# Where the sum over the feature blocks is made in four layer norms: eight accumulated products on TensorE, or one reduce on VectorE and one product

## The chip, the cores and the metric

One core of a Trainium2 chip runs the whole program. The metric is the device time of one execution in microseconds (us), and lower is better. The kernel before has a median of 3300.89 us over 3 runs (3300.62 to 3302.03).

## The reference, cut to what matters

The reference is a two-layer transformer trunk with two kinds of attention in each layer, a SwiGLU feed-forward block, and a layer norm behind the attention and behind the feed-forward block of each layer, so four norms in all. Only the norm matters here:

```python
def layer_norm(x, g, b):
    xf = x.astype(jnp.float32)
    mu = jnp.mean(xf, -1, keepdims=True)
    var = jnp.mean(jnp.square(xf - mu), -1, keepdims=True)
    y = (xf - mu) * lax.rsqrt(var + LN_EPS) * g.astype(jnp.float32) + b.astype(jnp.float32)
    return y.astype(x.dtype)
```

The mean runs over the 1024 features. There are 1056 tokens (1024 of the prompt and 32 of the sample).

## The kernel before

The residual stream is held feature-major: `Y` is a tensor of 128 partitions, `KB` = 8 blocks and `T` = 1056 tokens in float32, and feature k*128 + p of token t is `Y[p, k, t]`. A mean over the features is thus a sum over the 8 blocks and over the 128 partitions. TensorE makes both at once: `mean_w` is a 128x128 matrix that holds 1/1024 everywhere, and eight products with the eight blocks accumulate in one PSUM bank, after which every partition of the bank holds the mean.

The tokens are cut in three chunks of `CH` = 352. Each norm (LN0, LN1, LN2 and LN3) is a phase between two barriers: `before` makes each engine wait until TensorE, VectorE and ScalarE have all finished the phase before. Inside a norm the order on every engine is written out by hand:

- TensorE (`layer_norm` of the PE program) goes through `LN_MM`: mean of chunk 0, mean of chunk 1, variance of chunk 0, mean of chunk 2, variance of chunk 1, variance of chunk 2. Each is eight products of 128x352, and it raises `ln_mm` at the end. A variance reads the squares in `xf` and waits for `ln_sq`.
- VectorE: `centred(c)` waits for the mean and writes `yc = Y - mean` for the whole chunk (8 x 352 = 2816 elements in each partition). `normed(c)` waits for the deviation, takes the reciprocal of `sd`, and multiplies `yc` by it. `low(c)` makes the low half `Xl` of the split output, and `next_residual(c)` scales it into `Y`. The order is centred 0, centred 1, normed 0, centred 2, normed 1, low 0, normed 2, low 1, two residuals, low 2.
- ScalarE: `square(c)` squares `yc` into `xf`, `deviation(c)` writes the square root of the variance to `sd`, `affine(c)` applies gain and offset in eight instructions of 128x352, `rounded(c)` makes the high half `Xh`. The order is square 0, square 1, deviation 0, square 2, affine 0, deviation 1, rounded 0, affine 1, deviation 2, rounded 1, affine 2, rounded 2.

Products with a float32 `mean_w` appear in the profile as two TensorE instructions each, so a group of eight products is 16 rows there. The phases around the norms are the even attention layer (EV), the feed-forward blocks F0 and F1 (long dense TensorE loops), and the odd layer; LN3 is followed by 72 transposes that bring the output to token-major form.

Of the kernel before, what the change touches and what calls it, by code (L numbers as in the profile page):

```python
# [22 lines left out]
ALU = mybir.AluOpType  # L23
# [5 lines left out]
KB = D_MODEL // P  # L29
CH = T // 3  # L30
# [105 lines left out]
def add(*parts):  # L136
    out = {}
    for p in parts:
        for k, v in p.items():
# [2 lines left out]


LN_MM = {("mean", 0): 1, ("mean", 1): 2, ("var", 0): 3, ("mean", 2): 4, ("var", 1): 5, ("var", 2): 6}
LN_PART = dict(ln_mm=6, ln_yc=3, ln_sq=3, ln_sd=3, ln_rs=3, ln_xn=3, ln_x=24, ln_xh=3, ln_done=6)
FFN_PART = dict(units=6, jobs=12 + 3 * KB, dve_ev=3 * KB, gate=6, hid=6, hidh=6, hidl=6)
N_IDX = len(INDEX_TILES)
D0_PART = dict(units=3, jobs=9, act_ev=9, tgroups=len(TM_ALL) + 1, stores=32, scores=4 * N_IDX,
               relu=4 * N_IDX, acc=4 * N_IDX, dve=N_IDX - 1)
# [92 lines left out]
def mixer_phases(group):  # L242
    return [(name, STAGES[name][0], add(*stage_parts(name))) for name in MIXERS[group]]


PHASES = [("SETUP", 1, SETUP_PART), ("EV", 1, EV_PART), ("LN0", 1, LN_PART), ("F0", GROUPS, FFN_PART),
          ("LN1", 1, LN_PART), ("D0", 1, D0_PART), *mixer_phases("C"), *mixer_phases("D"),
          ("LN2", 1, LN_PART), ("F1", GROUPS, FFN_PART), ("LN3", 1, LN_PART)]
COUNT = {name: c for name, _, c in PHASES}
# [79 lines left out]
def build(nc, io):  # L329
    ctx = ExitStack()  # L330
    with ctx:
        def sb(name, shape, dt=F32, stack=ctx):
            return stack.enter_context(nc.sbuf_tensor(name, shape, dt))

        def sem(name):
            return ctx.enter_context(nc.semaphore(name))
# [8 lines left out]
        mean_w = sb("mean_w", [P, P])  # L345
# [82 lines left out]
        Y = sb("Y", [P, KB, T])  # L428
# [18 lines left out]
        with ExitStack() as s:  # L447
            yc = sb("yc", [P, KB, T], stack=s)
            xf = sb("xf", [P, KB, T], stack=s)
            sd = sb("sd", [P, T], stack=s)  # L450
# [8 lines left out]
        ps = ctx.enter_context(nc.psum_tensor("ps", [P, 8, 512], F32))  # L459

        def score_bank(m):
            return ps[:, 3 + 2 * m:5 + 2 * m, :].rearrange("p a b -> p (a b)")
# [7 lines left out]

        names = ["w_split", "d_done", "act_ev", "dve_ev", "t_done", "t_ev", "scores", "soft",
                 "ot_done", "low", "cache_hi", "negmax", "exps", "probs", "pv", "onorm", "oth", "otl", "bias_ld", "bias_ok", "rms",
                 "onfin", "dve", "pool", "sinkexp", "relu", "acc", "select", "ln_mm", "ln_yc", "ln_sq",
                 "ln_sd", "ln_rs", "ln_xn", "ln_x", "ln_xh", "ln_done", "gate", "hid", "hidh", "hidl",
                 "cache", "stores", "phase", "const_ld", "vec_ld", "rep_st", "setup_v", "setup_a", "setup_t",
                 "setup_p", "setup_xh", "out_ev", "out_st", "ki_ld",
# [4 lines left out]
        S = {n: sem(n) for n in names}  # L481
# [78 lines left out]
        def before(phase, engine, e):  # L560

            e.wait_ge(S["phase"], 3 * PHASE_NO[phase])
# [502 lines left out]
        def _(pe):  # L1065
# [191 lines left out]
            def end_phase():  # L1257
                pe.drain().then_inc(S["phase"], 1)  # L1258
# [194 lines left out]
            def layer_norm(phase):  # L1453
                before(phase, "pe", pe)
                at = At(phase)
                for what, c in LN_MM:
                    cs = slice(c * CH, (c + 1) * CH)
                    if what == "var":
                        pe.wait_ge(S["ln_sq"], at("ln_sq", c + 1))
                    src, bank = (Y, 2 * c) if what == "mean" else (xf, 2 * c + 1)  # L1460
                    for k in range(KB):
                        mm = pe.matmul(ps[:, bank, 0:CH], mean_w[:, :], src[:, k, cs], start=(k == 0), stop=(k == KB - 1))  # L1462
                    mm.then_inc(S["ln_mm"], 1)
                if phase != "LN3":

                    pe.wait_ge(S["ln_done"], at("ln_done", 6))
                    end_phase()

            def ffn(l):
# [36 lines left out]
                end_phase()  # L1506

            layer_norm("LN0")
            ffn(0)
            layer_norm("LN1")  # L1510


            before("D0", "pe", pe)
            at = At("D0")
# [12 lines left out]
            for n, t in enumerate(INDEX_TILES):  # L1527
                nq, q0, k0, nk, _, _ = tile_spec("D", t)
                for h in range(4):
# [4 lines left out]
                    for a in range(0, nk, 512):  # L1534
                        w = min(512, nk - a)
                        mm = pe.matmul(score_bank(h % 2)[0:nq, a:a + w], QI[hs, h // 2, q0:q0 + nq],  # L1536
                                       KI[hs, k0 + a:k0 + a + w], start=True, stop=True)
# [3 lines left out]
            mixers("C")  # L1541
            mixers("D")
            layer_norm("LN2")
            ffn(1)
            layer_norm("LN3")

            at = At("LN3")
            for t in range(NT + 1):
# [3 lines left out]
                for half in range(2):  # L1552
# [3 lines left out]
                    bank = ps[:, 6 + n % 2, :].rearrange("p (j c) -> p j c", j=4)  # L1556
# [451 lines left out]
        def _(dve):  # L2008
# [208 lines left out]
            def end_phase():  # L2217
                dve.drain().then_inc(S["phase"], 1)
# [163 lines left out]
            def layer_norm(phase, n, last=False):  # L2382
                before(phase, "dve", dve)
                at = At(phase)
                cs = [slice(c * CH, (c + 1) * CH) for c in range(3)]

                def all_blocks(row):
                    return row.rearrange("p (a t) -> p a t", a=1).to_broadcast([P, KB, CH])

                def centred(c):  # L2390
                    dve.wait_ge(S["ln_mm"], at("ln_mm", LN_MM["mean", c]))
                    dve.tensor_tensor(yc[:, :, cs[c]], Y[:, :, cs[c]], all_blocks(ps[:, 2 * c, 0:CH]), ALU.subtract).then_inc(S["ln_yc"], 1)

                def normed(c):
                    dve.wait_ge(S["ln_sd"], at("ln_sd", c + 1))
                    dve.reciprocal(sd[:, cs[c]], sd[:, cs[c]]).then_inc(S["ln_rs"], 1)
                    dve.wait_ge(S["ln_rs"], at("ln_rs", c + 1))
                    dve.tensor_tensor(yc[:, :, cs[c]], yc[:, :, cs[c]], all_blocks(sd[:, cs[c]]), ALU.mult).then_inc(S["ln_xn"], 1)  # L2398

                def low(c):  # L2400
                    if not last:
                        dve.wait_ge(S["ln_xh"], at("ln_xh", c + 1))
                        dve.tensor_tensor(Xl[:, :, cs[c]], xf[:, :, cs[c]], Xh[:, :, cs[c]].bitcast(F32), ALU.subtract)\
                            .then_inc(S["ln_done"], 1)

                def next_residual(c):
                    if not last:

                        dve.tensor_scalar(Y[:, :, cs[c]], xf[:, :, cs[c]], ALPHA, None, ALU.mult).then_inc(S["ln_done"], 1)

                centred(0)
                centred(1)
                normed(0)
                centred(2)
                normed(1)
                low(0)
                normed(2)
                low(1)
                next_residual(0)
                next_residual(1)  # L2420
                low(2)
                if not last:
                    end_phase()

            def ffn(l):
# [16 lines left out]
                end_phase()  # L2442

            layer_norm("LN0", 0)
            ffn(0)
            layer_norm("LN1", 1)


            before("D0", "dve", dve)
            at = At("D0")  # L2450
# [8 lines left out]
            for n, t in enumerate(INDEX_TILES):  # L2459
                nq, _, _, nk, _, _ = tile_spec("D", t)  # L2460
                acc = acc_s[0:nq, MASK_AT[t]:MASK_AT[t] + nk]
# [16 lines left out]
            mixers("C")  # L2478
            mixers("D")
            layer_norm("LN2", 2)  # L2480
            ffn(1)
            layer_norm("LN3", 3, last=True)
# [44 lines left out]
```

## Time and profile before

| | |
|---|---|
| median of 3 runs | 3300.89 us |
| the profiled execution, its own time | 3302.91 us |
| its span, first to last instruction | 3301.1 us |
| TensorE matmul busy | 2986.4 us (90%) |
| VectorE busy | 1441.7 us (44%) |
| ScalarE busy | 954.0 us (29%) |
| GpSimd busy | 769.2 us (23%) |
| mean granted TensorE clock | 0.928 |
| start of LN0, LN1, LN2, LN3 on TensorE | 675.28, 1503.21, 2400.28, 3229.27 us |

The span is what the trace covers, and 1.8 us of the execution's own time lies outside it. The granted clock is a share of the full 2.4 GHz, so 0.50 is 1.2 GHz. A stretch in which it reads between the two levels holds a change from one to the other.

### The profile page before, as it was taken

The page shows a single profiled execution, that of the slowest core. Times are in us where ns is not written, and L with a number is a line of the kernel's source. Part 1 is how long each engine was busy: PE and PEld are TensorE (multiplying, and loading weights), DVE is VectorE, ACT ScalarE, POOL GpSimd, SP SyncE. Part 2 cuts the span into 40 slices and gives each one's busy share as a digit, 9 for nine tenths or more (in the row PEclk, how much of TensorE's full clock was granted, in tenths as well). Part 3 has the DMA queues.
Part 4 walks back from the last instruction along what each step waited for, and adds up shares of the span by engine and source line. Part 5 has one row for each costly group of instructions (what it writes and reads, how often), then busy time and mean ns, then how long its engine had stood idle before and what let it go on. Part 6 is the DMA issues. An engine that isn't in the chain of part 4 may idle for free.

```text
span 3301.1 us, 47856 instructions
## 1 busy us (share of the span) xinstructions
PE 2986.4 (90%) x18006; PEld 2781.6 (84%) x18097; DVE 1441.7 (44%) x3446; ACT 954.0 (29%) x2265; POOL 769.2 (23%) x403
## 2 busy tenths in 40 slices
PE   7999999969999999996966676899969999999996
PEld 6999998949999999994655555788849999999994
DVE  3667434142223322235298888444552233222233
ACT  3778666041111011114321222354441110011114
POOL 2000002313333343331011111112013333433330
PEclk9999999989999999998766766899989999999998
DMA  5221213101111111110000010001001111111101
GB/s 141 60 74 58 64 59 109 38 20 44 46 44 44 38 51 44 44 44 5 10 18 17 18 30 1 27 20 34 8 20 45 44 44 44 44 52 44 44 25 53
DMA packets 209699, 138.00 MB, mean 42 GB/s; under 512 B 28082, under 2 KB 189554, under 8 KB 209586
## 3 DMA queue, kind: packets, MB, share of 16 engines
q1 hardware_dynamic: 208930, 136.27, 13.9%
q8 instruction: 68, 1.11, 0.1%
q10 hardware_dynamic: 656, 0.26, 0.0%
q14 instruction: 45, 0.37, 0.0%
HBM read 116.77 MB, written 19.71 MB: 41 GB/s over the span
## 4 chain that ended last, share of the span: by engine, by line
PE 78%; DVE 14%; ACT 6%; issue 2%; DMA 0%; POOL 0%; DVEq 0%; ACTq 0%; PEldq 0%; POOLq 0%
PE ps L1073 21%; PE ps L1075 20%; PE ps L1074 20%; DVE sel_mask L2039 5%; PE ps L1185 3%; PE ps L1364 3%; ACT xf L1912 2%; PE ps L1343 1%; DVE Y L2209 1%; PE ps L1462 1%; PE ps L1536 1%; PE ps L1097 1%; DVE yc L2398 1%; PE ps L1331 1%; PE ps L1332 1%
## 5 line engine op out<-in xcount | busy, mean ns | idle before, releaser
L1073 PE MATMUL ps<-Xh,w_hi 128*128 128x352 f32 (+3 forms) x3216 | 1056.4, 328 | 87.3 <-PEq L1258 77.5
L1074 PE MATMUL ps<-Xl,w_hi 128*128 128x352 f32 (+3 forms) x3216 | 1039.1, 323 | 0.0
L1075 PE MATMUL ps<-Xh,w_lo 128*128 128x352 f32 (+3 forms) x3216 | 1038.6, 323 | 0.0
L904 POOL TENSOR_TENSOR w_hi<-w_raw,zero 128x1024 fp32r<-128x1024 f32 x154 | 290.6, 1887 | 1850.3 <-PE ps L1075 1175.8
L1073 PEld LDWEIGHTS ps<-Xh,w_hi 128*128 128x128 f32 (+1 forms) x3216 | 608.8, 189 | 93.6 <-issue 56.2
L1074 PEld LDWEIGHTS ps<-Xl,w_hi 128*128 128x128 f32 (+1 forms) x3216 | 609.5, 190 | 1.0
L1075 PEld LDWEIGHTS ps<-Xh,w_lo 128*128 128x128 f32 (+1 forms) x3216 | 607.4, 189 | 0.5
L2434 DVE TENSOR_TENSOR hid_f<-ps,gate_s 128x352 f32<-128x352 f32 x132 | 69.3, 525 | 813.9 <-PE ps L1075 813.9
L906 POOL TENSOR_TENSOR w_lo<-w_raw,w_hi 128x1024 fp32r<-128x1024 f32 x154 | 373.6, 2426 | 12.1
L2441 DVE TENSOR_TENSOR Y<-ps,Y 128x352 f32<-128x352 f32 x528 | 274.7, 524 | 212.4 <-PE ps L1075 212.4
L1073 PE MATMUL ps<-Hh,w_hi 128*128 128x352 f32 x1056 | 343.6, 325 | 9.9 <-DVE Hl L2436 9.9
L1075 PE MATMUL ps<-Hh,w_lo 128*128 128x352 f32 x1056 | 340.7, 323 | 0.0
L1074 PE MATMUL ps<-Hl,w_hi 128*128 128x352 f32 x1056 | 338.9, 321 | 0.0
L1943 ACT ACTIVATE gate_s<-ps 128x352 f32<-128x352 f32 x132 | 61.3, 464 | 869.1 <-PE ps L1075 869.1
L1073 PEld LDWEIGHTS ps<-Hh,w_hi 128*128 128x128 f32 x1056 | 198.4, 188 | 16.1 <-DVE Hl L2436 16.1
L1947 ACT ACTIVATE Hh<-hid_f 128x352 fp32r<-128x352 f32 x132 | 65.8, 498 | 468.1 <-DVE hid_f L2434 468.1
L1074 PEld LDWEIGHTS ps<-Hl,w_hi 128*128 128x128 f32 x1056 | 198.4, 188 | 0.0
L1075 PEld LDWEIGHTS ps<-Hh,w_lo 128*128 128x128 f32 x1056 | 197.8, 187 | 0.0
L2039 DVE TENSOR_SCALAR_CACHE_REDUCE sel_mask<-acc_s,trial 128x384 bf16<-128x384 f32 (+6 forms) x224 | 190.9, 917 | 1.1
L1152 PE MATMUL ps<-KTC,QTC 64*128 64x256 f32 (+2 forms) x144 | 70.6, 618 | 74.0 <-DVE mxC L2098 74.0
L2436 DVE TENSOR_TENSOR Hl<-hid_f,Hh 128x352 fp32r<-128x352 f32 x132 | 95.4, 722 | 74.5 <-ACT Hh L1947 74.5
L1364 PE MATMUL ps<-eV,eProbT 128*128 128x64 f32 (+1 forms) x888 | 110.0, 273 | 2.5 <-ACT eProbT L1821 2.3
(232 smaller groups left out, 3723.7 us busy)
## 6 DMA issues: line engine op xcount, KB each, us to landing
w_raw<-in_w_ffn_in_dram SPq DMA_DIRECT2D x176, 256.0 KB, 3.2
w_raw<-in_w_ffn_out_dram SPq DMA_DIRECT2D x88, 256.0 KB, 2.7
w_raw<-in_w_in_even_dram SPq DMA_DIRECT2D x48, 256.0 KB, 3.3
w_raw<-in_w_in_odd_dram SPq DMA_DIRECT2D x26, 256.0 KB, 3.4
x_in<-in_x_prompt_dram SPq DMA_DIRECT2D x8, 512.0 KB, 8.8
w_raw<-in_w_out_even_dram SPq DMA_DIRECT2D x16, 256.0 KB, 3.3
w_raw<-in_w_out_odd_dram SPq DMA_DIRECT2D x16, 256.0 KB, 2.9
out_dram<-Y SPq DMA_DIRECT2D x8, 512.0 KB, 2.7
```

What stands on the lines that cost most here:

```text
L904: pool.tensor_tensor(view(WH[w][:, :]), raw, zeros, ALU.add).then_inc(S["w_split"], 1)
L906: pool.tensor_tensor(view(WL[w][:, :]), raw, view(WH[w][:, :]).bitcast(F32), ALU.subtract).then_inc(S["w_split"], 1)
L1073: pe.matmul(out, wh, hi, start=first, stop=False)
L1074: pe.matmul(out, wh, lo, start=False, stop=False)
L1075: return pe.matmul(out, wl, hi, start=False, stop=last)
L1152: mm = pe.matmul(out, M[kind].QT[h, qs], M[kind].KT[h, keys], start=True, stop=True)
L1185: mm = pe.matmul(ps[0:nq, 1 + t % 2, oc], M[kind].probT[0:w, m, j, 0:nq], M[kind].v_tm[0:w, v0 + j, vc], start=(j == 0), stop=(j == last))
L1364: mm = pe.matmul(e_out(n)[:, cols], eProbT[:, 4 * k + b, :], eV[g % 2][:, v0 + j, cols], start=(j == 0), stop=(j == last))
L2039: step(dve.tensor_scalar(sel_mask[0:nq, cols], acc_s[0:nq, cols], trial[0:nq, n:n + 1].bitcast(F32), None, ALU.is_ge, ALU.add, accum_out=n ...
L2434: dve.tensor_tensor(hid_f[:, b, cs], ps[:, 3 + c, 0:CH], gate_s[:, b, c, :], ALU.mult).then_inc(S["hid"], 1)
L2436: dve.tensor_tensor(Hl[:, b, cs], hid_f[:, b, cs], Hh[:, b, cs].bitcast(F32), ALU.subtract).then_inc(S["hidl"], 1)
L2441: dve.tensor_tensor(Y[:, m, cs], ps[:, j % 6, 0:CH], Y[:, m, cs], ALU.add).then_inc(S["dve_ev"], 1)
```

## The change

VectorE gets a new step `block_sum(c)`: one reduce instruction that adds the eight blocks of a chunk and writes 352 sums to `sd[:, chunk]`. TensorE's mean of a chunk becomes one product of `mean_w` with these sums, and waits for them by the new semaphore `ln_sum`. The place `sd` is free at that time: the deviation of the same chunk is written there later, after the product. The variance keeps its eight products. VectorE's order becomes sum 0, sum 1, centred 0, sum 2, centred 1, then as before. The reduce reads `Y` with the block index innermost (`p k t -> p t k`), so two values that it reads one after the other lie 1056 elements, or 4224 bytes, apart.

```diff
-LN_PART = dict(ln_mm=6, ln_yc=3, ln_sq=3, ln_sd=3, ln_rs=3, ln_xn=3, ln_x=24, ln_xh=3, ln_done=6)
+LN_PART = dict(ln_mm=6, ln_sum=3, ln_yc=3, ln_sq=3, ln_sd=3, ln_rs=3, ln_xn=3, ln_x=24, ln_xh=3, ln_done=6)
@@ TensorE
                 for what, c in LN_MM:
                     cs = slice(c * CH, (c + 1) * CH)
-                    if what == "var":
+                    if what == "mean":
+                        pe.wait_ge(S["ln_sum"], at("ln_sum", c + 1))
+                        mm = pe.matmul(ps[:, 2 * c, 0:CH], mean_w[:, :], sd[:, cs], start=True, stop=True)
+                    else:
                         pe.wait_ge(S["ln_sq"], at("ln_sq", c + 1))
-                    src, bank = (Y, 2 * c) if what == "mean" else (xf, 2 * c + 1)
-                    for k in range(KB):
-                        mm = pe.matmul(ps[:, bank, 0:CH], mean_w[:, :], src[:, k, cs], start=(k == 0), stop=(k == KB - 1))
+                        for k in range(KB):
+                            mm = pe.matmul(ps[:, 2 * c + 1, 0:CH], mean_w[:, :], xf[:, k, cs], start=(k == 0), stop=(k == KB - 1))
                     mm.then_inc(S["ln_mm"], 1)
@@ VectorE
+                def block_sum(c):
+                    dve.tensor_reduce(sd[:, cs[c]], Y[:, :, cs[c]].rearrange("p k t -> p t k"), axis=mybir.AxisListType.X,
+                                      op=ALU.add).then_inc(S["ln_sum"], 1)
+
@@
+                block_sum(0)
+                block_sum(1)
                 centred(0)
+                block_sum(2)
                 centred(1)
                 normed(0)
                 centred(2)
```

On TensorE, this is the norm LN0 between the last product of the even layer and the jump into F0, before. A row here is one product of the program, and `Y` marks a mean, `xf` a variance:

```order
L1075 MATMUL ps<-Xh,w_lo 128x352
L1462 MATMUL ps<-Y,mean_w 128x352 x16
L1462 MATMUL ps<-xf,mean_w 128x352 x8
L1462 MATMUL ps<-Y,mean_w 128x352 x8
L1462 MATMUL ps<-xf,mean_w 128x352 x16
L1471 UNCONDITIONAL_BRANCH
```

The same place in the changed kernel, where `sd` marks a mean:

```order
L1075 MATMUL ps<-Xh,w_lo 128x352
L1460 MATMUL ps<-sd,mean_w 128x352 x2
L1464 MATMUL ps<-xf,mean_w 128x352 x8
L1460 MATMUL ps<-sd,mean_w 128x352
L1464 MATMUL ps<-xf,mean_w 128x352 x16
L1473 UNCONDITIONAL_BRANCH
```

The 24 products of the three means are now 3, and the order of means and variances stays. On VectorE, this is the start of LN0 before, behind the last 24 additions to `Y`:

```order
L2376 SCALAR_TENSOR_TENSOR Y<-Y,ps 128x352 x24
L2392 TENSOR_TENSOR yc<-Y,ps 128x8x352 x2
L2396 RECIPROCAL sd<-sd 128x352
L2398 TENSOR_TENSOR yc<-yc,sd 128x8x352
L2392 TENSOR_TENSOR yc<-Y,ps 128x8x352
```

And in the changed kernel:

```order
L2378 SCALAR_TENSOR_TENSOR Y<-Y,ps 128x352 x24
L2393 TENSOR_REDUCE sd<-Y 128x352 x2
L2398 TENSOR_TENSOR yc<-Y,ps 128x8x352
L2393 TENSOR_REDUCE sd<-Y 128x352
L2398 TENSOR_TENSOR yc<-Y,ps 128x8x352
L2402 RECIPROCAL sd<-sd 128x352
L2404 TENSOR_TENSOR yc<-yc,sd 128x8x352
L2398 TENSOR_TENSOR yc<-Y,ps 128x8x352
```

Two reduces stand ahead of the first centring, and a third stands ahead of the second.

## Rows read from the trace of the kernel before

**Rows 1.** The page, part 4: shares of the chain that ended last.

```profile
PE 78%; DVE 14%; ACT 6%; issue 2%; DMA 0%; POOL 0%; DVEq 0%; ACTq 0%; PEldq 0%; POOLq 0%
```

**Rows 2.** The chain in order of time, first half of LN0: start, length, what.

```profile
675.18 0.06 DVEq L2218
...
675.28 5.01 PE ps L1462 x16
...
680.39 3.10 DVE yc L2392
...
683.51 2.56 ACT xf L1902
...
686.12 5.01 PE ps L1462 x16
...
691.15 0.56 ACT sd L1906
...
691.74 2.37 DVE sd L2396
...
694.13 3.09 DVE yc L2398
697.22 3.01 DVE yc L2392
...
707.37 0.45 ACT sd L1906
...
718.03 0.45 ACT sd L1906
```

**Rows 3.** The chain, the start of LN1 and of LN3.

```profile
1503.21 5.01 PE ps L1462 x16
...
3229.27 5.01 PE ps L1462 x16
```

**Rows 4.** Instructions in order of time in LN0: start, length, idle time before.

```profile
685.05 3.09 DVE L2392 TENSOR_TENSOR yc<-Y,ps 128x2816 f32<-128x2816 f32 x1 [1.57 <-PE ps L1462]
```

```profile
688.18 2.55 ACT L1902 ACTIVATE xf<-yc 128x2816 f32<-128x2816 f32 x1 [2.11 <-DVE yc L2392]
```

```profile
695.69 4.90 PE L1462 MATMUL ps<-xf,mean_w 128*128 128x352 f32 x16
```

**Rows 5.** VectorE groups of the whole program by shape: count, busy us, mean ns.

```profile
L2392 DVE TENSOR_TENSOR yc<-Y,ps 128x2816 f32<-128x2816 f32 x12 | 37.0, 3085 | 27.2 <-PE ps L1462 27.2
...
L2039 DVE TENSOR_SCALAR_CACHE_REDUCE sel_mask<-acc_s,trial 128x1024 bf16<-128x1024 f32 x32 | 40.8, 1275 | 0.0
...
L2039 DVE TENSOR_SCALAR_CACHE_REDUCE sel_mask<-acc_s,trial 128x896 bf16<-128x896 f32 x32 | 36.5, 1142 | 0.0
...
L2409 DVE TENSOR_SCALAR Y<-xf 128x2816 f32<-128x2816 f32 x6 | 9.5, 1620 | 0.0
...
L2059 DVE TENSOR_TENSOR_SCAN run<-equal,zero 128x1024 f32<-128x1024 f32 x1 | 2.3, 2283 | 0.0
```

**Rows 6.** TensorE groups by line, 675 to 709 us (LN0).

```profile
L1462 PE MATMUL ps<-Y,mean_w 128*128 128x352 f32 x48 | 14.6, 461 | 0.7 <-DVEq L2218 0.7
```

**Rows 7.** TensorE in order of time: variance 2 of LN1, first product of D0.

```profile
1530.78 6.67 PE L1462 MATMUL ps<-xf,mean_w 128*128 128x352 f32 x16 [2.27 <-ACT xf L1902]
```

```profile
1562.61 0.63 PE L1073 MATMUL ps<-Xh,w_hi 128*128 128x352 f32 x1 [25.16 <-PEq L1258]
```

**Rows 8.** Stretches: length, PE, PEld, DVE, ACT, POOL busy, granted clock, DMA.

```profile
702.00:704.00 2.00, 1.15 (x4) 0.83 (x5) 0.00 (x0) 2.00 (x4) 0.00 (x0) 1.00 0.00 0
```

```profile
1530.50:1531.00 0.50, 0.22 (x1) 0.23 (x2) 0.00 (x0) 0.50 (x2) 0.00 (x0) 0.76 0.00 0
1531.00:1534.00 3.00, 3.00 (x6) 1.75 (x7) 0.00 (x0) 3.00 (x6) 0.00 (x0) 0.50 0.00 0
...
1566.00:1568.00 2.00, 2.00 (x8) 2.00 (x8) 0.00 (x0) 0.00 (x0) 0.00 (x0) 0.50 0.00 0
1568.00:1570.00 2.00, 2.00 (x13) 2.00 (x13) 0.00 (x0) 0.47 (x1) 0.00 (x0) 0.92 0.00 0
```

More of the change, by code:

```diff
@@ L472, in build @@
                  "ot_done", "low", "cache_hi", "negmax", "exps", "probs", "pv", "onorm", "oth", "otl", "bias_ld", "bias_ok", "rms",
-                 "onfin", "dve", "pool", "sinkexp", "relu", "acc", "select", "ln_mm", "ln_yc", "ln_sq",
+                 "onfin", "dve", "pool", "sinkexp", "relu", "acc", "select", "ln_mm", "ln_sum", "ln_yc", "ln_sq",
                  "ln_sd", "ln_rs", "ln_xn", "ln_x", "ln_xh", "ln_done", "gate", "hid", "hidh", "hidl",
```

## The prediction

> **What bounds the kernel now.** I read the shares of the chain first: TensorE has 78% of it, which comes from the dense phases that the change leaves alone [rows 1]. The norms are short islands between barriers in which the three engines hand one chunk to each other, so the next view is the chain in order of time inside a norm [rows 2]. The reader should follow one hand-over after the other in LN0. VectorE's drain at 675.18 opens the barrier. TensorE makes mean 0 in 5.01 us, VectorE centres chunk 0 in 3.10 from 680.39, ScalarE squares it in 2.56, TensorE makes variance 0 in 5.01 from 686.12, ScalarE takes the deviation at 691.15, and VectorE starts the reciprocal at 691.74. From there VectorE goes on without a pause through normed 0 and centred 2 (697.22), and the rest of the norm hangs on centred 2 and on ScalarE's eight affine instructions. The other norms start with the same row [rows 3]. What matters is thus the time from the barrier to the start of the first reciprocal: 16.5 us now, and everything that follows in the norm moves with it. The groups by shape then price an instruction, and the granted clock prices TensorE's part.
>
> **What goes.** The three means are 48 TensorE instructions of 14.6 us busy, though their busy times overlap [rows 6]; by the chain 16 of them take 5.01 us, so 0.30 us from start to start with about 0.46 for the last. One product is two of them: 0.76 us. On the path this removes only mean 0: 5.01 becomes 0.76. Mean 1 ended late enough that centred 1 waited 1.57 us for it [rows 4]; that wait goes too. Mean 2 lay between variances 0 and 1 and was hidden: variance 1 starts at 695.69 and lasts 4.90, to 700.6 [rows 4], and its deviation is taken at 707.37 [rows 2]. Ending it 4 us earlier buys nothing.
>
> **What comes.** Three reduces over 2816 elements. The trace holds no reduce of this form. Its nearest relative is the compare with a running count, 1275 ns for 1024 elements and 1142 for 896 [rows 5]: 133 ns for 128 elements, 1.04 ns each, plus 0.21 fixed. For 2816 that gives 3.14 us, close to the 3.09 of the centring with as many elements. Bounds: from below 1.62 us, the scaling of 2816 elements [rows 5]; from above the scan, 2283 ns for 1024 elements, so 2.2 ns each and some 6.2 us for 2816 [rows 5]. I take 3.14, as the counting instruction does the same kind of work: one input, one sum. Two instructions in a row overlap a little: normed 0 and centred 2 take 6.10 us together (694.13 to 697.22 + 3.01 [rows 2]), 0.08 less than twice 3.09. So I count 3.06 from start to start for a reduce that another instruction follows.
>
> Both sum 0 and sum 1 stand ahead of centred 0, and nothing covers them. Centred 0 starts at 675.24 + 2 x 3.06 = 681.36, where it started at 680.39. Mean 0 itself is ready at 678.4 + 0.8 = 679.2 and is not what it waits for. **Term one: +0.97 us.** Behind it the hand-overs keep their lengths: square 0 starts at 684.5 and variance 0 at 687.1.
>
> **Term two is the clock.** Before, TensorE ran from 675.28 on with one pause of 1.1 us, at full clock, and variance 0 took 5.01. Now it is idle to 678.4, works 0.76, is idle to 681.4, works 0.76 on mean 1, and is idle for 4.9 us until 687.1. In LN1 a pause of 2.27 us ahead of variance 2 was enough: the clock went from 1.00 to 0.50 at about 1530.76, as 0.76 in that half microsecond says, and the 16 instructions took 6.67 us [rows 7, 8]. The same pause in LN0 did no harm, the clock there is 1.00 [rows 8]. With 1.5 us of work in 11.8 I expect 1.2 GHz at the start of variance 0 in every norm. How long it stays: 3.4 us behind the start in LN1 (6.67 - 5.01 = 1.66 lost, half of that time), and behind LN1's end from 1562.61 to about 1568.3, since 1566 to 1568 is at 0.50 and 1568 to 1570 at 0.92 [rows 7, 8]. That is 5.7 us, of which half is lost, 2.85. I take the middle: variance 0 costs 5.01 + 2.3 = 7.3 us. **Term two: +2.3 us** (1.7 to 2.9).
>
> Variance 0 ends at 694.4, the deviation starts 3.3 us later than before, and so does the reciprocal (695.0). Check the other input of that deviation: on ScalarE it stands behind square 1. Centred 1 now follows centred 0 (3.03) and sum 2 (3.06), starts at 687.45, ends at 690.55, and the square of 2.55 [rows 4] ends at 693.1. This is 2.0 us later than the old 691.15 but ahead of 694.4, so it is covered; it is what remains if the clock costs nothing.
>
> The new waits of TensorE hold up little: behind the one for sum 1 stands variance 0, which isn't ready before 687.1 while sum 1 is there at 681.4; behind the one for sum 2 (done at 687.5) stands variance 1, and TensorE is busy with variance 0 then. Later on nothing new appears. Mean 2 and variance 1 follow variance 0 at once (0.6 + 5.0 us, to about 700.1, even some 4 more at 1.2 GHz), while deviation 1 wants variance 1 at 707.4 + 3.3. Variance 2 can start 11.1 us behind the reciprocal (697.22 + 3.01 + 2.55 against 691.74 [rows 2, 4]), costs at most twice 4.9, and deviation 2 stands 26.3 behind the reciprocal (718.03), so 5 us are left. The feed-forward phase started at 1.2 GHz before and will again.
>
> **The sum** is 0.97 + 2.3 = 3.3 us for each norm, four norms, +13.1 us. Against the profiled execution's own 3302.91 this is 3316.0; that execution lies 2.0 above the median of the runs, so the forecast for the median is 3300.89 + 13.1 = 3314.0.
>
> **Rival one: the reads with a step of 4224 bytes are slow.** The profile has no VectorE instruction that steps this way over its values, so nothing in it speaks against; that every large row above reads neighbours is the reason to doubt my 3.14. If each value costs two steps, the reduce takes about 6.0 us, which is also what the scan's rate gives. Then centred 0 starts at 687.2, sum 2 ends at 696.3, centred 1 at 699.4, square 1 at 702.0, and it, not variance 0 (693.0 + 7.3 = 700.3), holds the deviation: 702.0 against 691.15, +10.8 for each norm, +43 in all, 3344. The Trainium skill, page "Advanced Engine Details and Errata", section "SBUF Cachelines", says that SBUF is read in lines of 16 bytes and that at least two hits on a line are needed to run at full speed. It gives no figure for VectorE. By that rule the reduce, which hits each line once before it leaves it, would be slow and this rival would be the outcome; no row here shows it.
>
> **Rival two: the clock holds.** If the short products keep the clock at 1.00, square 1 holds the deviation: +2.0 for each norm, +8, 3309. The 2.27 us pause that was enough in LN1 speaks against it.
>
> **Rival three, on the other side: the reduce is fast and the clock holds.** If the reduce ran at the rate of the scaling (1.62 us, 1.58 from start to start), centred 0 would start at 678.4, 2.0 earlier, and with variance 0 at 5.01 the norm would gain 2.0, four norms 8: 3293. The price decides at 2.4 us a reduce at full clock, where three reduces, two centrings and square 1 reach 691.15; with the clock down by 2.3 it would need 1.4, less than any row. The counting row of 1.04 ns an element speaks against it. The Trainium skill, page "VectorE: DVE Perf Modes", section on the perf-mode tier table, says that this reduce exists only at one element a cycle; by it this rival cannot happen.
>
> **How the numbers follow.** Forecast (reduce near 3.1, clock down) 0.57, its own range 3310 to 3319. Rival one, with slowdowns between 1.3 and 2 taken in, 0.32. Rival two 0.05. Rival three 0.02. The last 0.04 are small effects that cancel most of it, such as a clock change in a dense phase that now falls elsewhere. The range of 3308 to 3345 starts below the held clock and ends at the doubled reduce. A difference under 0.2% (6.6 us) can't be told from no change here: faster 0.02, same 0.05, slower 0.93.
>
> **What would show it.** Right: three reduces of about 3.1 us in each norm, no idle time on VectorE ahead of centred 0, a clock of 0.50 when variance 0 starts, its 16 instructions over 6.7 to 7.9 us, and the first reciprocal some 19.8 us behind the barrier. Wrong: reduces far from 3.1 us move the result by 2 us per us and norm while variance 0 holds, and by 3 once square 1 does; a clock of 1.00 at variance 0 takes 1.3 a norm away; and if the path from the reciprocal on is not of the old length, something waits that I counted as covered.

## The result, and the profile after

| | before | changed |
|---|---|---|
| median | 3301.46 us (4 runs, 3300.62 to 3308.22) | 3327.89 us (4 runs, 3324.98 to 3340.53) |
| ratio | | 1.0083, 95% interval 1.0053 to 1.0113 |
| span of the profiled execution | 3301.1 us | 3338.6 us |
| VectorE busy | 1441.7 us | 1499.6 us |
| TensorE matmul busy | 2986.4 us | 2963.6 us |

The changed kernel is slower by 26 us. The forecast was 3314, the range 3308 to 3345.

The chain in order of time shows where a norm grew. This is the first half of LN1 in the changed kernel (start, length, what), which answers to [rows 2]:

```profile
1515.25 9.84 DVE sd L2393 x2
1525.09 2.99 DVE yc L2398
1528.08 4.92 DVE sd L2393
1533.01 3.00 DVE yc L2398
1536.03 2.55 ACT xf L1904
1538.59 0.45 ACT sd L1908
1539.06 2.37 DVE sd L2402
```

VectorE's last addition of F0 ends at 1515.13. Two reduces follow, then centred 0, the third reduce, centred 1, square 1, the deviation of chunk 0, and the reciprocal at 1539.06, which is 23.93 us behind that addition. In the kernel before it is 16.56 in every norm. TensorE is no longer on this stretch of the chain. All four norms agree: 23.94, 23.93, 23.95 and 23.98 us, so +7.39 each and 29.6 together. From the reciprocal on, the norm has its old length: 43.15, 42.94 and 43.13 us to the first product of the next phase in LN0 to LN2 (43.14, 42.94 and 43.14 before), and 17.58 to the first transpose in LN3 (17.64 before).

The group by line gives the price of a reduce (count, then shortest, median and longest in ns):

```profile
L2393 DVE TENSOR_REDUCE sd<-Y x12: 4881/4974/5012, 680.1 to 3271.4; 128x352 f32<-128x2816 f32 x12
```

It takes 4.97 us, where the prediction had 3.14. TensorE in LN1, in order of time, answers to [rows 7]:

```profile
1520.38 1.51 PE L1460 MATMUL ps<-sd,mean_w 128*128 128x352 f32 x2 [5.82 <-DVE sd L2393]
1525.14 1.54 PE L1460 MATMUL ps<-sd,mean_w 128*128 128x352 f32 x2 [3.26 <-DVE sd L2393]
1530.72 7.49 PE L1464 MATMUL ps<-xf,mean_w 128*128 128x352 f32 x16 [4.04 <-ACT xf L1904]
```

And stretches of the same norm, with the columns of [rows 8]; the granted clock is the third figure from the end:

```profile
1514.00:1517.00 3.00, 0.56 (x4) 0.27 (x2) 2.42 (x3) 0.20 (x1) 2.28 (x2) 1.00 0.01 3
1517.00:1520.00 3.00, 0.00 (x0) 0.00 (x0) 3.00 (x1) 0.00 (x0) 3.00 (x2) 0.79 0.00 0
1520.00:1525.00 5.00, 1.51 (x2) 0.50 (x2) 5.00 (x2) 0.00 (x0) 3.19 (x2) 0.50 0.26 56
...
1530.00:1533.00 3.00, 2.28 (x4) 1.52 (x5) 3.00 (x2) 0.67 (x1) 0.00 (x0) 0.50 0.00 0
```

TensorE falls to 1.2 GHz (0.50) while it waits for the first sum, so that even one mean product takes 1.5 us in place of 0.76, and variance 0 takes 7.49 in place of 5.00. In the four norms it takes 6.95, 7.49, 7.57 and 7.92. But it ends at 1538.21, and square 1 at 1538.58: the clock's cost is hidden here, and only in LN3 do the two end together.

The profiled execution is the slowest of the four. Its surplus of 37.5 us over the profile before is 29.6 from the norms, 4.8 that had already gathered when the even layer ended (679.95 against 675.18), and 3.1 in the rest. Over all profiles of this study, whose code up to there is the same, that point lies between 674.75 and 680.39: this is noise, and it is why the starts of reciprocals are counted from VectorE's last addition below. The odd layer, which no run edits, scatters more: from the end of LN1 to the last addition ahead of LN2 it took 830.5 to 840.9 us in these profiles. A median of a few runs can therefore lie several us off what the four norms add up to.

### The profile page after: what moved, and what is told of

The parts are those of the page before. It is cut to its first block, busy times and chain, and to the rows that moved or that the text cites. A ratio compares the mean times of both kernels' runs of the same rounds, so it can differ in the third digit from the quotient of the medians.

```text
span 3338.6 us, 47532 instructions
## 1 busy us (share of the span) xinstructions
PE 2963.6 (89%) x17838; PEld 2763.7 (83%) x17929; DVE 1499.6 (45%) x3458; ACT 954.7 (29%) x2265; POOL 769.6 (23%) x403
## 4 chain that ended last, share of the span: by engine, by line
PE 76%; DVE 15%; ACT 6%; issue 2%; DMA 0%; POOL 0%; DVEq 0%; ACTq 0%; PEldq 0%; POOLq 0%
PE ps L1073 21%; PE ps L1074 20%; PE ps L1075 20%; DVE sel_mask L2041 5%; PE ps L1185 3%; PE ps L1364 3%; ACT xf L1914 2%; DVE sd L2393 2%; PE ps L1343 1%; DVE Y L2211 1%; PE ps L1538 1%; PE ps L1097 1%; DVE yc L2404 1%; PE ps L1331 1%; PE ps L1332 1%
## 5 line engine op out<-in xcount | busy, mean ns | idle before, releaser
L1464 PE MATMUL ps<-xf,mean_w 128*128 128x352 f32 x192 | 78.2, 574 | 42.5 <-ACT xf L1904 42.5
```

The costliest lines, as they stand in the source:

```text
L1464: mm = pe.matmul(ps[:, 2 * c + 1, 0:CH], mean_w[:, :], xf[:, k, cs], start=(k == 0), stop=(k == KB - 1))
```

## The experiments

Two things had to be told apart. Why does a reduce take 4.97 us: the step of 4224 bytes between the values it reads (theory A, rival one of the prediction), or a fixed extra for each of its 352 outputs (theory B)? And are the other terms of the sum (two sums ahead of centred 0, the clock) right once the reduce costs what I had assumed?

### The reduce by itself

Here `far` is chunk 0 of `Y` viewed as `p t k`, `cut(j)` views neighbours in groups of j, and `wide` is one column of `mean_w`, repeated. The cut leaves out the other group sizes and the other two multiplications.

```diff
+                if phase == "LN0":
+                    red(sd[:, 0:CH], far)
+                    red(sd[:, CH:2 * CH], cut(8))
+                    red(yf[:, 5632:6336], cut(4))
...
+                    mul(yf[:, KB * CH:2 * KB * CH].rearrange("p (t k) -> p t k", k=KB), far, wide.to_broadcast([P, CH, KB]))
```

> The kernel before with ten extra VectorE instructions at the start of LN0, each over 2816 elements a partition, whose results nobody uses: a reduce by eights with the 4224-byte step as in the change; reduces by 8, 4, 2, 16, 32 and 352 over neighbours; and three multiplications, all contiguous, with a far-stepped read, and with a far-stepped write. Theory A (the step between reads is what makes the reduce take 4.96 us): the reduces over neighbours all take 3.0 to 3.2 us whatever their group, and the far-stepped multiplication takes as long as the reduce, 4.9. Theory B (each output of the reduce costs a fixed extra, 4.96 - 3.0 = 1.96 us over 352 outputs or 5.6 ns each): the reduce by 8 over neighbours takes 4.96 too, by 4 6.9, by 2 10.8, by 16 4.0, by 32 3.5, by 352 3.0, and the far-stepped multiplication 3.1.

Three readings in order of time from three stretches of VectorE, the reduce by 8 over neighbours, the contiguous multiplication, and the one with the far read:

```profile
682.61 3.08 DVE L2418 TENSOR_REDUCE sd<-Y 128x352 f32<-128x2816 f32 x1
```

```profile
700.56 3.09 DVE L2421 TENSOR_TENSOR yc<-Y,mean_w 128x2816 f32<-128x2816 f32 x1
```

```profile
703.56 4.94 DVE L2421 TENSOR_TENSOR yc<-Y,mean_w 128x2816 f32<-128x2816 f32 x1
```

And the groups by shape of the same stretch (count, busy us, mean ns):

```profile
L2421 DVE TENSOR_TENSOR xf<-Y,mean_w 128x2816 f32<-128x2816 f32 x1 | 4.9, 4932 | 0.0
...
L2418 DVE TENSOR_REDUCE yc<-Y 128x704 f32<-128x2816 f32 x1 | 3.1, 3082 | 0.0
L2418 DVE TENSOR_REDUCE sd<-Y 128x8 f32<-128x2816 f32 x1 | 3.1, 3082 | 0.0
L2418 DVE TENSOR_REDUCE yc<-Y 128x1408 f32<-128x2816 f32 x1 | 3.1, 3081 | 0.0
```

Whether 8 or 1408 sums come out, a reduce over neighbours takes 3.08 us for 2816 elements. Theory B is out. The far step costs the same 4.9 us on a multiplication, and it costs that on its output side too (4932 ns). Theory A holds, and the price isn't one of reducing.

A second look asked at which step the price begins:

```diff
+                    def step(s, n, at):
+                        src = flat[:, 0:n * 8 * s].rearrange("p (t j s) -> p t j s", j=8, s=s)[:, :, :, 0]
+                        red(yf[:, at:at + n], src)
```

> The kernel before with nine extra reduces by eights at the start of LN0 whose results nobody uses: twice the far one of the change, then with 2, 3, 4, 6, 8 and 16 elements (8 to 64 bytes) between the values read, over 2816, 2816, 2112, 1408, 1056 and 528 elements, and the far one again when TensorE has come to rest. If a full-speed read needs two hits on a line of 16 bytes, step 2 costs 1.04 ns an element, and steps of 4 and more some 1.7, step 3 between them. If only a large step costs, the small ones stay at 1.04. If TensorE's reads add to the far reduce, the first two are longer than the last.

In order of time, the second far reduce and step 2 (8 bytes):

```profile
681.09 5.07 DVE L2417 TENSOR_REDUCE sd<-Y 128x352 f32<-128x2816 f32 x1
686.06 3.10 DVE L2417 TENSOR_REDUCE yc<-Y 128x352 f32<-128x2816 f32 x1
```

Step 3, from a stretch of its own:

```profile
689.05 3.86 DVE L2417 TENSOR_REDUCE yc<-Y 128x352 f32<-128x2816 f32 x1
```

Steps 4, 6, 8 and 16, from the groups by shape:

```profile
L2417 DVE TENSOR_REDUCE yc<-Y 128x264 f32<-128x2112 f32 x1 | 3.9, 3861 | 0.0
...
L2417 DVE TENSOR_REDUCE yc<-Y 128x176 f32<-128x1408 f32 x1 | 2.6, 2605 | 0.0
...
L2417 DVE TENSOR_REDUCE yc<-Y 128x132 f32<-128x1056 f32 x1 | 2.0, 2047 | 0.0
L2417 DVE TENSOR_REDUCE yc<-Y 128x66 f32<-128x528 f32 x1 | 1.0, 1043 | 0.0
```

Taking off 0.15 us (3.08 less 2816 elements at 1.04 ns), an element costs 1.05 ns at a step of 2, 1.32 at 3, 1.76 at 4, 1.74 at 6, 1.80 at 8, 1.69 at 16, and the far reduce with TensorE at rest took 4.89 us, 1.68 an element. So the price is there in part at 12 bytes, is complete at 16 and does not grow after that. The Trainium skill, page "Advanced Engine Details and Errata", section "SBUF Cachelines", says that at least two hits on a 16-byte line are needed for full speed; these steps agree with it. The penalty, for which the page has no figure, is a factor of 1.6 to 1.7 here.

### The prediction's sum with the reduce that it assumed

```diff
-                    dve.tensor_reduce(sd[:, cs[c]], Y[:, :, cs[c]].rearrange("p k t -> p t k"), axis=mybir.AxisListType.X,
+                    dve.tensor_reduce(sd[:, cs[c]].rearrange("p (k t) -> p k t", k=KB), Y[:, :, cs[c]].rearrange("p k (t j) -> p k t j", j=KB),
+                                      axis=mybir.AxisListType.X,
                                       op=ALU.add).then_inc(S["ln_sum"], 1)
```

> The changed kernel, but the reduce adds eight neighbouring tokens in place of the eight blocks (same 2816 elements in, 352 out; the means are wrong numbers, the work is the same in kind and order). Theory A: the reduce falls to about 3.1 us, and then the sum of the prediction should hold: first reciprocal 3.3 us later than before in each norm, 3314 us. Theory B: the reduce stays at 4.96 and the time at about 3328.

```profile
L2393 DVE TENSOR_REDUCE sd<-Y x12: 3075/3078/3086, 677.8 to 3244.8; 128x352 f32<-128x2816 f32 x12
```

This reduce adds eight neighbouring tokens in place of the eight blocks, so the kernel leaves out the true mean; the work keeps its size and order. With 3.08 us a reduce the reciprocals start 19.67, 20.40, 20.40 and 18.92 us behind the last addition: +3.3 in the mean, as the prediction's sum has it. Variance 0 took 7.20, 7.93, 7.92 and 6.45. The median of four runs is 3321.0 (3313.2 to 3324.3), ratio 1.0055 with an interval of 1.0038 to 1.0072, so +13 to +24 us; the sum's +13.1 is at its lower end. The profiled execution took 3313.22.

The same kernel with TensorE kept busy shows the clock's part alone:

```diff
+WARM = {("mean", 0): 4, ("mean", 1): 3, ("var", 0): 7}
...
+                    for k in range(WARM.get((what, c), 0)):
+                        pe.matmul(ps[:, 6, 0:CH], mean_w[:, :], Y[:, k, cs], start=True, stop=True)
```

> The reduce over neighbouring tokens (3.08 us; the means are wrong numbers) with 4, 3 and 7 unused products on TensorE ahead of its waits for sum 0, sum 1 and square 0. Nothing here meets GpSimd's reads, so it shows term two alone. If the clock is on the path: clock 1.00 and 5.0 us for variance 0, and the first reciprocal 18.5 us behind the barrier, set by square 1, against 20.3 and 18.8 in the norms of the run without these products; 1.2 us a norm in the mean, some 5 us in all less than with the near reduce alone. If it is not, the same time as the near reduce alone.

TensorE in LN1 of this kernel, in order of time; `Y` marks the unused products:

```profile
1510.05 0.86 PE L1463 MATMUL ps<-sd,mean_w 128*128 128x352 f32 x2 [0.36 <-DVE sd L2396]
1510.75 4.30 PE L1460 MATMUL ps<-Y,mean_w 128*128 128x352 f32 x14
1515.63 5.00 PE L1467 MATMUL ps<-xf,mean_w 128*128 128x352 f32 x16 [0.58 <-ACT xf L1907]
```

Fourteen useless products make the kernel faster. The clock stays at 1.00 in LN1 until 1530.9, behind the reciprocal at 1522.04; variance 0 takes 5.00 in all four norms, and the reciprocals start at 18.25 to 18.27, set by square 1. (Variance 2, ahead of which there are no such products, still took 7.1 to 7.3 us.) That is 1.6 us a norm less than with the near reduce alone, where 1.2 had been expected, and +1.7 over the kernel before. The median is 3307.6 (10 runs), ratio 1.0020, interval 1.0011 to 1.0030. Its interval does not touch that of the near reduce alone. Term two of the prediction is real: it is worth 1.6 us a norm here, where the prediction had 1.3 (3.3 with the clock down, 2.0 with the clock held). The medians are 13 us apart, twice the 6.4 that four norms give; the rest was not traced.

### The same products in the changed kernel as it is

```diff
+WARM = {("mean", 0): 7, ("mean", 1): 6, ("var", 0): 7}
```

> The changed kernel as it is, with 7, 6 and 7 unused products ahead of the same three waits. With a reduce of 4.96 us square 1 ends only some 23 us behind the barrier, later than variance 0 even at 1.2 GHz in three norms of four; so the clock should be worth no more than 0.6 us in any norm, and the time should be that of the changed kernel, 3325 to 3330. A rival that has the clock as the main cost expects a gain of 2 us a norm, some 3320.

Variance 0 took 5.00 us in all four norms, and the reciprocals still started 24.26, 24.23, 24.25 and 24.14 us behind, 0.3 later than without. The median is 3328.0 (ratio 1.0090, 1.0066 to 1.0113), the same as the changed kernel. The clock is off the path once a reduce takes 5 us, as this run was expected to show. The 0.3 us come from the reduces themselves, which take longer while TensorE reads; VectorE in LN1, in order of time:

```profile
1510.79 10.04 DVE L2396 TENSOR_REDUCE sd<-Y 128x352 f32<-128x2816 f32 x2
...
1523.74 5.10 DVE L2396 TENSOR_REDUCE sd<-Y 128x352 f32<-128x2816 f32 x1
```

### Another order of the sums

```diff
                 block_sum(0)
-                block_sum(1)
                 centred(0)
-                block_sum(2)
+                block_sum(1)
                 centred(1)
+                block_sum(2)
```

> The changed kernel with VectorE's order sum 0, centred 0, sum 1, centred 1, sum 2. If the two sums ahead of centred 0 are what makes it late, centred 0 starts 4.96 + 0.9 us behind the barrier in place of 9.8, square 1 ends near 20.3 and the reciprocal waits for sum 2, 22.6 us behind the barrier against 23.8: 1.2 us a norm and some 5 us in all less than the changed kernel. If the number of reduces ahead of the reciprocal is what counts (three in both, and the waits for the means are now in the open), no gain.

The gain did not come; of the two outcomes named, it is the second. Centred 0 did start early, 6.8 us behind the last addition in place of 9.9, but the reciprocals start at 24.31 to 24.45, 0.4 later than in the changed kernel. VectorE in LN1, in order of time, tells why:

```profile
1525.62 4.98 DVE L2393 TENSOR_REDUCE sd<-Y 128x352 f32<-128x2816 f32 x1
1532.23 3.09 DVE L2398 TENSOR_TENSOR yc<-Y,ps 128x2816 f32<-128x2816 f32 x1 [1.63 <-PE ps L1460]
1535.24 5.06 DVE L2393 TENSOR_REDUCE sd<-Y 128x352 f32<-128x2816 f32 x1
1540.21 2.35 DVE L2402 RECIPROCAL sd<-sd 128x352 f32<-128x352 f32 x1
```

The reciprocal follows sum 2 without a pause, as the expectation had it, but sum 2 ends 24.5 us behind the last addition and not 22.6. Each centring now waits for its mean product, and at 1.2 GHz that wait is 1.6 to 1.7 us where 0.9 was counted: 1.6 us for the two, and nearly all of the miss. TensorE in the same norm:

```profile
1521.07 1.51 PE L1460 MATMUL ps<-sd,mean_w 128*128 128x352 f32 x2 [5.82 <-DVE sd L2393]
1530.66 1.54 PE L1460 MATMUL ps<-sd,mean_w 128*128 128x352 f32 x2 [8.07 <-DVE sd L2393]
1531.99 7.05 PE L1464 MATMUL ps<-xf,mean_w 128*128 128x352 f32 x16
```

A second effect was overlooked in the expectation: square 0 is ready at 1528.3, but variance 0 stands behind mean 1 in TensorE's order, and mean 1 waits for sum 1 until 1530.66. It costs nothing here, since variance 0 still ends at 1539.04, ahead of sum 2 at 1540.3. The median is 3335.4 (4 runs), the ratio 1.0094 (1.0069 to 1.0119).

### The sum as additions of contiguous halves

```diff
+                    half = KB // 2
+                    dve.tensor_tensor(yc[:, 0:half, cs[c]], Y[:, 0:half, cs[c]], Y[:, half:KB, cs[c]], ALU.add).then_inc(S["ln_sum"], 1)
+                    dve.wait_ge(S["ln_sum"], at("ln_sum", 3 * c + 1))
+                    dve.tensor_tensor(yc[:, 0:2, cs[c]], yc[:, 0:2, cs[c]], yc[:, 2:4, cs[c]], ALU.add).then_inc(S["ln_sum"], 1)
+                    dve.wait_ge(S["ln_sum"], at("ln_sum", 3 * c + 2))
+                    dve.tensor_tensor(sd[:, cs[c]], yc[:, 0, cs[c]], yc[:, 1, cs[c]], ALU.add).then_inc(S["ln_sum"], 1)
```

> The changed kernel, but the block sum is three additions of contiguous halves (1408, 704 and 352 elements, each waiting for the one ahead) in place of one reduce. By the durations of additions with these sizes about 1.6 + 0.9 + 0.5 = 3.0 us, plus some 0.1 for each wait. Both theories of the reduce expect the same here, some 3.1 to 3.3 us a sum and 3314 to 3316 us; it tests the terms of the prediction: centred 0 about 1.0 to 1.4 us later than before, clock at 1.2 GHz when variance 0 starts, and the reciprocal 3.3 us later.

Without far steps a sum should have taken some 3.1 us. It did in LN3 alone, where the reciprocal starts at 18.95. In LN0 to LN2 the first two took 7.8 and 5.2. VectorE in LN1:

```profile
1514.24 2.76 DVE L2394 TENSOR_TENSOR yc<-Y 128x1408 f32<-128x1408 f32 x1
1517.03 2.91 DVE L2396 TENSOR_TENSOR yc<-yc 128x704 f32<-128x704 f32 x1
1519.98 2.10 DVE L2398 TENSOR_TENSOR sd<-yc 128x352 f32<-128x352 f32 x1
1522.00 3.76 DVE L2394 TENSOR_TENSOR yc<-Y 128x1408 f32<-128x1408 f32 x1
1525.80 0.89 DVE L2396 TENSOR_TENSOR yc<-yc 128x704 f32<-128x704 f32 x1
```

GpSimd in the same stretch:

```profile
1513.62 1.89 POOL L904 TENSOR_TENSOR w_hi<-w_raw,zero 128x1024 fp32r<-128x1024 f32 x1 [30.30 <-PE ps L1075]
1515.60 3.60 POOL L906 TENSOR_TENSOR w_lo<-w_raw,w_hi 128x1024 fp32r<-128x1024 f32 x1
1519.16 2.54 POOL L904 TENSOR_TENSOR w_hi<-w_raw,zero 128x1024 fp32r<-128x1024 f32 x1
```

At the start of these norms GpSimd splits the weights of the next phase. An addition of 704 elements takes 0.89 us when GpSimd is at rest and 2.91 when it works, one of 352 takes 0.52 or 2.10, and GpSimd's own instruction grows from 2.36 to 3.60. Each is held up by the other. The Trainium skill, page "SBUF — State Buffer", section "Who interferes with whom", says that a VectorE instruction with two SBUF inputs and a GpSimd instruction that reads SBUF exclude each other, and that one with a single SBUF input (outside the modes that use two ports) is free of that. The runs agree on the first. On the second they agree for reduces over neighbours, 3.08 us in every norm; the far reduces that open a norm of the changed kernel took 4.97 us beside GpSimd and 4.88 in LN3 without it, TensorE idle in both, so they are not quite free of it. The median was 3339.1 (ratio 1.0112, 1.0095 to 1.0128), the longest of these variants, though its interval overlaps that of the other order, and the 3314 to 3316 that were expected were missed by 23 us. With the unused products ahead of the waits:

> As the kernel with three additions, and TensorE makes 4, 3 and 7 products of the old mean (results unused, in a PSUM bank of their own) ahead of its waits for sum 0, sum 1 and square 0, so that it is hardly idle. If the clock is what makes variance 0 late (term two), the clock stays at 1.00, variance 0 takes 5.0 us, and square 1 holds the deviation: 2.0 to 2.4 us a norm over the kernel before, about 3309 to 3311, some 4 to 5 us less than with the additions alone. If the clock is not on the path, the time is that of the additions alone.

Variance 0 took 5.00 us, and the reciprocals moved from 26.39, 27.16, 27.40 and 18.95 us to 25.22, 25.21, 25.23 and 18.33. This is 1.5 us a norm in the mean, in the expected direction; the level of 3309 to 3311 was missed by the collisions (median 3328.4, ratio 1.0079, 1.0058 to 1.0099).

### A version that beats both

The runs leave one cheap use of VectorE: it is idle for 5.2 us while mean 0 is made, and a reduce loses hardly anything to GpSimd. So only mean 0 is shared, half the blocks to each engine, from the kernel before:

```diff
+                    shared = (what, c) == ("mean", 0)
-                    for k in range(KB):
+                    for k in range(KB // 2 if shared else KB):
                         mm = pe.matmul(ps[:, bank, 0:CH], mean_w[:, :], src[:, k, cs], start=(k == 0), stop=(k == KB - 1))
+                    if shared:
+                        pe.wait_ge(S["ln_sum"], at("ln_sum", 1))
+                        mm = pe.matmul(ps[:, bank, 0:CH], mean_w[:, :], sd[:, cs], start=False, stop=True)
...
+                dve.tensor_reduce(sd[:, cs[0]], Y[:, KB // 2:KB, cs[0]].rearrange("p k t -> p t k"), axis=mybir.AxisListType.X,
+                                  op=ALU.add).then_inc(S["ln_sum"], 1)
                 centred(0)
```

> From the kernel before: only mean 0 is shared between the engines. VectorE reduces blocks 4 to 7 of chunk 0 (1408 elements with the far step, 1.76 ns each, 2.5 us) while TensorE makes the products of blocks 0 to 3 (2.5 us), and one more product adds the sums; everything else is as before. If the account of this study holds (one single-input reduce in time in which VectorE was idle, no meeting with GpSimd, TensorE busy from the barrier to the end of mean 1, so full clock at variance 0), centred 0 starts 3.4 us behind VectorE's last addition in place of 5.2, variance 0 takes 5.0, and the reciprocal starts 14.8 us behind in place of 16.56: 1.8 us a norm, 7 in all, 3293 against 3300. Rival: TensorE's wait for the sums or the earlier hand-over drops the clock at variance 0, which costs 1.7 to 2.9 us a norm and leaves no gain or a loss of up to 4 us.

TensorE in LN1 of this kernel, in order of time:

```profile
1507.83 2.63 PE L1463 MATMUL ps<-Y,mean_w 128*128 128x352 f32 x8 [0.66 <-DVEq L2222]
1510.58 0.86 PE L1466 MATMUL ps<-sd,mean_w 128*128 128x352 f32 x2
1511.27 4.90 PE L1463 MATMUL ps<-Y,mean_w 128*128 128x352 f32 x16
1517.20 5.00 PE L1463 MATMUL ps<-xf,mean_w 128*128 128x352 f32 x16 [1.03 <-ACT xf L1906]
```

The half reduce takes 2.65 us beside four products of 2.63, variance 0 stays at 5.00, and the reciprocals start 15.06 to 15.11 us behind in place of 16.56: 1.46 us a norm, 5.9 in all, of the 7 expected; the reduce was 0.15 longer than assumed and the hand-over to the fifth product (the second row) took the rest. The median is 3293.18 (9 runs) against 3302.63 (14 runs): ratio 0.9973, interval 0.9962 to 0.9983, which is faster by 6 to 13 us; the 5.9 of the norms lies at the lower end of that.

## Why the prediction was right

The sign held, and the time lies in the range, but 14 us above the forecast: +26 us where the sum had +13. What held is the account of the stretch that grows. What did not is the line that carried 3314 (0.57): a reduce of 3.14 us with variance 0 holding the deviation. Rival one (0.32) came in its milder half, with square 1 holding it, and the range reached that far because that rival was in it. The term that was mis-sized is the price of a reduce.

- **What bounds the kernel.** The stretch from the barrier to the first reciprocal was the one that moved, and everything behind it kept its length (+0.01, 0.00, -0.01 and -0.06 us). Right.
- **What goes.** A product of the sums costs 0.76 us at full clock, as worked out; at 1.2 GHz, where they ran, 1.5. No centring waited for them. Right.
- **The price of the reduce.** The prediction took 3.14 us and said that every row it rests on reads neighbours. That was the weak place: 3.14 is right for neighbours (3.08 measured) and wrong for this read (4.97). The outcome is rival one in its milder half, 1.6 times and not 2. With 4.97 (4.9 from start to start) put into the prediction's own chain, square 1 ends 3 x 4.9 + 2 x 3.0 + 2.6 = 23.3 us behind the start and holds the deviation; 23.93 less the old 16.56 gives the 7.4 that was measured. Its rule of 3 us per us once square 1 holds gives the same: 5.5 for the 1.83 us that the reduce is longer, on top of 3.3 less the 1.3 that square 1 had to spare, 7.5 in all. For the doubled reduce it had 10.8, with the same instruction holding.
- **Term one, the two sums ahead of centred 0.** +0.97 us with a reduce of 3.14; 6.13 against 5.21, +0.92, with the near reduce. Right as a mechanism; in the changed kernel it is +4.7.
- **Term two, the clock.** Variance 0 took 6.5 to 7.9 us in the near run and 7.0 to 7.9 in the changed kernel, against 7.3 forecast. It is on the path with the near reduce, as the run with the busy TensorE shows by taking it away, and off the path in the changed kernel, as the same products there show by changing nothing. The prediction had the condition for that, in rival one.
- **Nothing later.** Confirmed for the changed kernel; variance 2, too, ran at 1.2 GHz in LN1 (8.00 us) and was covered. The stretch from the reciprocal to the next phase stays the same within 0.03 us in LN0 to LN2 of every run. In LN3 the near reduce shifted the first transpose by 0.9 us (variance 2 took 7.59), but the chain runs through ScalarE there, and ScalarE's first write of the output starts 36.95 us behind the reciprocal in that run and in the kernel before, and 36.96 in the changed kernel.

## What to carry to other kernels

Price a VectorE instruction by how it reads as well as by how many elements it has: with 16 bytes or more between the values that it reads it ran 1.6 to 1.7 times as long here, and as long with a step of 4224 bytes on the output. Taking work from an engine that sets the path helps only as far as the other engine was idle at that moment: all eight blocks on VectorE cost 26 us, half the blocks of one chunk gained some 6 to 13. TensorE, given less to do, ran its next products at 1.2 GHz, 7.0 to 7.9 us for variance 0 in place of 5.0; whether that costs anything depends on what else the next step waits for, nothing in the changed kernel and 1.6 us a norm with the near reduce. After each new order, follow the chain again: with sum 1 behind centred 0 the holder was sum 2, and no longer square 1.

## What was not expected of the hardware

- The far reduce depends a little on what runs beside it. With the other engines at rest it took 4.88 to 4.89 us (LN3 of the changed kernel, and the last one of the run over steps), beside GpSimd alone 4.97 (LN1 of the changed kernel), beside TensorE's products without GpSimd 5.02 to 5.03 (LN3 of the run with unused products), and beside both 5.04 to 5.13. Reduces over neighbours showed nothing of it (3.08 either way). Why is open.
- A short VectorE instruction with two SBUF inputs can lose more than its own length to GpSimd's splitting: 0.52 us became 2.10 and 0.89 became 2.91.
